# Output projection: token rows made by VectorE in 32x32 blocks straight from PSUM, in place of TensorE transposes

### What does this kernel compute?

```python
mix = jnp.concatenate([o_a * silu(g_a), o_b * silu(g_b)], axis=-1)   # (320, 4096)
h = x + jnp.einsum('btm,md->btd', mix, w_out)                        # w_out (4096, 4096)
y = rmsnorm(h, final_g)                                              # row by row
```

### What was edited?

The four banks of the sums become one PSUM tensor `main` of four banks. When a half is done, VectorE transposes its sums from there in blocks of 32 x 32 into `rows_` (token rows, in a part of `keep` that is free by then): 16 instructions for each half, in three parts of 6, 5 and 5 behind three successive low-part splits. Each instruction takes 32 partitions of PSUM and 2 x 3 x 32 or 2 x 2 x 32 elements of each (the third set of tokens has only 64 rows). The copies to `stg`, the 12 transposes of each turn, `last_turn` and the semaphore `f_t` are gone; the residual adds `rows_` in place of `wide`. In the last part the third token set adds up in a bank of `wide` in place of bank 0, and the wait in front of it is gone.

```diff
-        bank = [root.enter_context(nc.psum_tensor(f"bank{i}", [P, 512], F32)) for i in range(4)]
+        main = root.enter_context(nc.psum_tensor("main", [P, 4 * 512], F32))
+        bank = [main[:, 512 * i:512 * i + 512] for i in range(4)]
...
                     else:
-                        dve.wait_ge(stored[half], 16 * quad0)
-                        dve.wait_ge(turned, q)
-                    for n_ in range(2):
+                        turned(dve, half, 0)
+                    for n_ in range(0 if turned else 2):
...
-                        else:
-                            copy = nc.vector.tensor_copy(stg[half][:, n_, :], sums)
-                    copy.then_inc(evac[half], 1)
+                    if turned is None:
+                        copy.then_inc(evac[half], 1)
...
+            rows_ = keep[:, D:D + 3 * 4 * P].rearrange("p (i n) -> p i n", i=3)
...
-            SETS = (2, 3, 0)
+            SETS = (bank[2], bank[3], sbank[0])
+            PIECES = [(a, j) for a in range(4) for j in range(4)]
+            PART = (6, 5, 5)
+
+            def turn_part(dve, half, part):
+
+                at_ = sum(PART[:part])
+                for a, j in PIECES[at_:at_ + PART[part]]:
+                    sets = 3 if 32 * j < N_S else 2
+                    src = main[32 * a:32 * a + 32, 2 * half * 512:(2 * half + 2) * 512].rearrange("p (n i t) -> p n i t", n=2, i=4)
+                    dst = rows_[32 * j:32 * j + 32, :, half * HB:half * HB + HB].rearrange("p i (n c) -> p n i c", n=2)
+                    ins = nc.vector.transpose(dst[:, :, 0:sets, 32 * a:32 * a + 32], src[:, :, 0:sets, 32 * j:32 * j + 32])
+                    if (a, j) == PIECES[-1]:
+                        ins.then_inc(evac[half], 1)
...
                     if i == 0:
                         dve.wait_ge(f_x, q * 48 + 48)
-                        dve.wait_ge(f_t, q + 1)
-                    nc.vector.tensor_tensor(cols, sbank[i][0:r, :], cols, ALU.add).then_inc(f_add, 1)
+                        dve.wait_ge(evac[1], q + (segs["out"][4] + 2))
+                    nc.vector.tensor_tensor(cols, rows_[0:r, i, :], cols, ALU.add).then_inc(f_add, 1)
...
             def dve_out_weave(dve, q, j):
+                if j < 2:
+                    turn_part(dve, 1, j + 1)
                 if j == 2:
                     residual(dve, q - 1)
+                if j in (CH, CH + 1):
+                    turn_part(dve, 0, j - CH + 1)
...
                     mm.then_inc(chunk_used if m < CH - 1 else f_prod, 1)
-                    if m == 1:
-                        last_turn(pe)
...
-            def turn(pe, q):
-
-                quad0 = segs["out"][4]
-                pe.wait_ge(evac[0], q + (quad0 + 1))
-                pe.wait_ge(evac[1], q + (quad0 + 2))
-                pe.wait_ge(f_add, q * 3)
-                for i, (c0, r) in enumerate(TT):
-                    for n in range(4):
-                        tr = nc.tensor.transpose(sbank[i][0:r, n * P:(n + 1) * P], stg[n // 2][:, n % 2, c0:c0 + r], ident[:])
-                tr.then_inc(f_t, 1)
-
-            def pe_out_weave(pe, q, j):
-                if j == 2:
-                    turn(pe, q - 1)
```

More of the change, by code:

```diff
@@ L374, in dve_quad @@
                                                            pairs[:, T_P - FREE:LATE, :], AX.X, ALU.add)
-                        elif turned is None:
+                        else:
                             copy = nc.vector.tensor_tensor(stg[half][:, n_, :], sums, rstdB[:], ALU.mult)
-                        else:
-                            copy = nc.vector.tensor_copy(stg[half][:, n_, :], sums)
-                    copy.then_inc(evac[half], 1)
+                    if turned is None:
+                        copy.then_inc(evac[half], 1)
                 if weave:
@@ L1420, in dve_weave @@
                     nc.vector.tensor_scalar(oN, sbank[3][:, 0:HD], st1[:, 2:3], None, ALU.mult).then_inc(e_on, 1)
-            (f_mul, f_hi, f_lo, f_t, f_add, f_sq, f_gq, f_g, f_sum, f_rt, f_rf, f_x, f_prod) = (sem(n) for n in (
-                 "f_mul", "f_hi", "f_lo", "f_t", "f_add", "f_sq", "f_gq", "f_g", "f_sum", "f_rt", "f_rf", "f_x", "f_prod"))
+            (f_mul, f_hi, f_lo, f_add, f_sq, f_gq, f_g, f_sum, f_rt, f_rf, f_x, f_prod) = (sem(n) for n in (
+                 "f_mul", "f_hi", "f_lo", "f_add", "f_sq", "f_gq", "f_g", "f_sum", "f_rt", "f_rf", "f_x", "f_prod"))
             f_y = {e: sem(f"f_y_{e}") for e in ("act", "dve")}
@@ L1579, in dve_gating @@
                     gate_close(dve, NQ - 1, 1, gate)
+                if j in (3 * CH // 2, 3 * CH // 2 + 1):
+                    turn_part(dve, 0, j - 3 * CH // 2 + 1)
             def act_out_weave(act, q, j):
@@ L1596, in last_residual @@
                 cols = y[i][0:r, half_cols(half)]
-                turned = bank[SETS[i]][0:r, 0:HB] if half else sbank[i][0:r, 0:HB]
+                turned = SETS[i][0:r, 0:HB] if half else rows_[0:r, i, 0:HB]
                 nc.vector.tensor_tensor(cols, turned, cols, ALU.add).then_inc(f_add, 1)
-            def last_turn(pe):
-                pe.wait_ge(evac[0], segs["out"][4] + Z + 1)
-                pe.wait_ge(f_add, 3 * Z)
-                for i, (c0, r) in enumerate(TT):
-                    for n in range(2):
-                        tr = nc.tensor.transpose(sbank[i][0:r, n * P:(n + 1) * P], stg[0][:, n, c0:c0 + r], ident[:])
-                tr.then_inc(f_t, 1)
             def dve_out_weave(dve, q, j):
+                if j < 2:
+                    turn_part(dve, 1, j + 1)
                 if j == 2:
                     residual(dve, q - 1)
+                if j in (CH, CH + 1):
+                    turn_part(dve, 0, j - CH + 1)
             def dve_end_weave(dve, q, j):
@@ L1615, in dve_end_weave @@
                     dve.wait_ge(f_x, 48 * NQ_OUT)
-                    dve.wait_ge(f_t, Z + 1)
+                    dve.wait_ge(evac[0], segs["out"][4] + Z + 1)
                     for i in range(3):
@@ L1637, in set_products @@
                     wh, wl = (w[:, kk, :] for w in weights[m])
-                    sums = bank[SETS[i]][0:r, 0:HB]
+                    sums = SETS[i][0:r, 0:HB]
                     nc.tensor.matmul(sums, XH[:, k, c0:c0 + r], wh, start=m == 0 and kk == 0, stop=False)
@@ L1650, in pe_last_half @@
                     for i in range(3 if m < NOW else 1):
-                        if m == 0 and i == 2:
-                            pe.wait_ge(evac[0], Z + (quad0 + 1))
                         mm = set_products(pe, i, m)
                     mm.then_inc(chunk_used if m < CH - 1 else f_prod, 1)
-                    if m == 1:
-                        last_turn(pe)
                 for i in (1, 2):
@@ L1780, in on_scalar @@
                 act_quad(act, "ga", NQ - 1, then_mix(act_weave, act_mix), gate=gate, open_end=True)
-                act_quad(act, "out", 0, mix_weave(act_mix, act_gating), turned=f_t)
+                act_quad(act, "out", 0, mix_weave(act_mix, act_gating), turned=True)
                 with act.Fori(1, NQ_OUT - 1) as q:
-                    act_quad(act, "out", q, act_out_weave, turned=f_t)
-                act_quad(act, "out", Z, act_end_weave, True, turned=f_t, homes=homes)
+                    act_quad(act, "out", q, act_out_weave, turned=True)
+                act_quad(act, "out", Z, act_end_weave, True, turned=True, homes=homes)
                 act.wait_ge(f_g, NQ_OUT)
@@ L1795, in on_vector @@
                 dve_quad(dve, "ga", NQ - 1, then_mix(dve_weave, dve_mix), gate=gate, open_end=True)
-                dve_quad(dve, "out", 0, mix_weave(dve_mix, dve_gating), turned=f_t, first=True)
+                dve_quad(dve, "out", 0, mix_weave(dve_mix, dve_gating), turned=turn_part, first=True)
                 nc.vector.memset(sq[:], 1.0).then_inc(f_sum, 1)
                 with dve.Fori(1, NQ_OUT - 1) as q:
-                    dve_quad(dve, "out", q, dve_out_weave, turned=f_t)
-                dve_quad(dve, "out", Z, dve_end_weave, True, turned=f_t, homes=homes)
+                    dve_quad(dve, "out", q, dve_out_weave, turned=turn_part)
+                dve_quad(dve, "out", Z, dve_end_weave, True, turned=turn_part, homes=homes)
                 dve.wait_ge(f_gq, 16 * NQ_OUT)
@@ L1819, in on_tensor @@
                 with pe.Fori(1, Z) as q:
-                    pe_quad(pe, "out", q, pe_out_weave)
-                pe_quad(pe, "out", Z, pe_out_weave, stop=CH)
+                    pe_quad(pe, "out", q)
+                pe_quad(pe, "out", Z, stop=CH)
                 pe_last_half(pe)
```

### What does the profiler show before the change?

The page is one execution under the profiler, slowest core; times in us unless marked ns, Lnnn a source line. Parts: engine busy times, 40 slices in busy tenths (PEclk is TensorE's granted clock), DMA queues, the critical chain, the costliest instruction groups (busy, mean ns, idle before and its releaser), DMA issues. The chain is left out here.

```text
span 2126.0 us, 39179 instructions
## 1 busy us (share of the span) xinstructions
PE 2101.1 (99%) x14385; PEld 2001.3 (94%) x14393; DVE 1157.3 (54%) x1393; ACT 743.1 (35%) x925; POOL 406.7 (19%) x568
## 2 busy tenths in 40 slices
PE   8999999999999999999999999999999999999997
PEld 7888888899999999999999999999999999999997
DVE  4554554455555545566786767565555744444344
ACT  5333333332323233333332223333333433333333
POOL 0100000021211010135661102222222411111100
PEclk8999999999999999999999999999999999999999
DMA  6677777755554565666656557777777855555454
GB/s 194 206 207 221 211 217 207 222 157 155 153 156 136 176 188 172 178 193 173 196 186 199 178 149 233 226 226 235 234 232 227 254 174 160 162 165 160 152 157 144
DMA packets 340687, 402.43 MB, mean 189 GB/s; under 512 B 20332, under 2 KB 316460, under 8 KB 340360
## 3 DMA queue, kind: packets, MB, share of 16 engines
q1 hardware_dynamic: 293944, 292.43, 46.8%
q0 software_dynamic: 28688, 89.39, 13.3%
q10 hardware_dynamic: 17984, 19.67, 2.8%
HBM read 374.04 MB, written 31.51 MB: 191 GB/s over the span
## 5 line engine op out<-in xcount | busy, mean ns | idle before, releaser
L244 DVE TENSOR_TENSOR lo<-raw,hi 128x1024 fp32r<-128x1024 f32 (+1 forms) x550 | 700.8, 1278 | 666.7 <-ACT hi L239 666.6
L268 PE MATMUL bank<-XX,hi 128*128 128x320 f32 x3328 | 1051.7, 316 | 5.8 <-DVE lo L244 3.5
L270 PE MATMUL bank<-XX,lo 128*128 128x320 f32 x3328 | 1030.3, 310 | 0.0
L269 PE MATMUL bank<-XX,hi 128*128 128x320 f32 x3328 | 1030.0, 309 | 0.0
L239 ACT ACTIVATE hi<-raw 128x1024 fp32r<-128x1024 f32 (+1 forms) x550 | 575.1, 1052 | 867.5 <-PE bank L270 531.2
L268 PEld LDWEIGHTS bank<-XX,hi 128*128 128x128 f32 x3328 | 626.9, 188 | 15.6 <-issue 8.8
L269 PEld LDWEIGHTS bank<-XX,hi 128*128 128x128 f32 x3328 | 627.0, 188 | 2.1
L270 PEld LDWEIGHTS bank<-XX,lo 128*128 128x128 f32 x3328 | 626.5, 188 | 0.0
L255 PE MATMUL bank<-XX,hi 128*128 128x512 f32 x1024 | 355.7, 392 | 0.0
L256 PE MATMUL bank<-XX,lo 128*128 128x256 f32 x1024 | 286.7, 280 | 0.0
L255 PEld LDWEIGHTS bank<-XX,hi 128*128 128x128 f32 x1024 | 191.5, 187 | 42.3 <-issue 0.2
(11 more groups left out here) (283 smaller groups left out, 1453.9 us busy)
## 6 DMA issues: line engine op xcount, KB each, us to landing
raw<-w_in SPq DMA_DIRECT2D x416, 512.0 KB, 3.9
raw<-w_out SPq DMA_DIRECT2D x128, 512.0 KB, 3.7
deck<-cache_k POOLq DMA_DIRECT2D x64, 256.0 KB, 4.1
projT<-stg ACTq DMA_DIRECT2D x36, 320.0 KB, 2.9
keep<-cache_v POOLq DMA_DIRECT2D x40, 256.0 KB, 3.4
deck<-cache_v POOLq DMA_DIRECT2D x24, 256.0 KB, 3.9
ipg<-cache_idx_k POOLq DMA_DIRECT2D x64, 64.0 KB, 2.5
wp<-w_pool POOLq DMA_DIRECT2D x4, 1024.0 KB, 5.8
```

The costliest lines, as they stand in the source:

```text
L244: nc.vector.tensor_tensor(low, raw[:, slot, :, 0:width], high.bitcast(F32), ALU.subtract).then_inc(lo_ready, 1)
L268: nc.tensor.matmul(sums, wh, XH[:, k, :], start=first, stop=False)
L269: nc.tensor.matmul(sums, wh, XL[:, k, :], start=False, stop=False)
L270: mm = nc.tensor.matmul(sums, wl, XH[:, k, :], start=False, stop=last)
```

### How long did it take before?

| what | value |
|---|---|
| time, median of 3 runs | 2123.09 us (2122.0 to 2129.28) |
| the profiled execution's own time | 2127.56 us |
| its span | 2126.0 us |
| PE (TensorE matmul) busy | 2101.1 us, 99% |
| PEld (TensorE weight load) busy | 2001.3 us, 94% |
| DVE (VectorE) busy | 1157.3 us, 54% |
| ACT (ScalarE) busy | 743.1 us, 35% |
| POOL (GpSimd) busy | 406.7 us, 19% |

### Faster or slower?

New time over old: 0.9963, so close to no change.

The changed kernel takes 2117.25 us (median of 13 runs, 2114.36 to 2121.36), the kernel before 2124.1 us (median of 13, 2121.85 to 2131.09). The ratio is 0.9963 with a 95% interval of 0.9953 to 0.9974: faster by 0.37%, or 7.9 us (5.5 to 10.0 us by the interval); the two medians themselves are 6.9 us apart. The profiled execution took 2120.24 us, its span is 2118.7 us.

A forecast was written before the change was run, and what follows sets the result against it. TensorE was taken to set the pace in the output projection, with VectorE keeping split chunks coming. The sum was 2123.1 - 9.2 (seven turns) - 0.3 (last turn) = 2114 us, range 2110 to 2122.

The forecast's parts named there:

- seven turns of 12 transposes: Output projection, TensorE: removing them was to save about 1.31 us each, 9.2 us in all.
- priced by the distance between starts: TensorE at a turn: 1.61 us between products around it, less 0.30 us for two steps, gives about 1.31 us.
- The last turn: Its six transposes precede a 0.85 us TensorE idle; removal counted as 0 to 0.7 us, 0.3 us in the sum.
- The cost of the blocks: VectorE, output projection: 32 block transposes a quad at 0.3 to 0.4 us, about 11 us; load 30 of 52 us.
- the way to a slower kernel, VectorE pacing the stage: Output projection: at 1.3 us per block transpose, some 9 us more a quad, about 2185 us; slower by over 0.5%: chance 0.08.
- One reading in the forecast: Output projection: one quad was taken as 52 us, TensorE busy throughout and VectorE with 21.16 us of work.
- the price at which VectorE would begin to pace the stage: Output projection: above about 1 us per block transpose, 32 of them and 19 us of other work fill the quad.

### Why was the prediction right, and where its terms ended?

The forecast was 2114 us with a range of 2110 to 2122; 2117.25 us were measured. **The main cause of the gain is the time that seven turns of 12 transposes took in TensorE's queue, 1.31 us for each turn.** The output projection works in quads of 512 output columns, each in two halves; from its first to its last finished half it took 389.31 us before and 380.16 us after, 9.15 us less, and 7 x 1.31 is 9.2.

- **The turns are the gain, and nothing else of the change is.** With only the seven turns left out of the kernel before, the stretch took 380.16 us and the kernel 2116.16 us; with seven sets of the same transposes, which nobody reads or waits for, put back into the changed kernel, 389.32 us and 2123.0 us (the kernel before took 2123.52 us beside them). The removed copies, the removed semaphore and the shorter wait of the residual are worth nothing by themselves.
- **A transpose was priced by the distance between starts.** A transpose's own row says 0.27 us, and 84 of those would have been 23 us; matmuls overlap, and the products on both sides of a turn show that the twelve take 1.31 us together, 0.109 us each. The Trainium skill, page "TensorE: Matmul & The Clock Gate", Part 4 on the transpose mode, names about 275 ns for a 128x128 transpose (bf16) in a kernel. The trace agrees on the duration (0.27 us here, float32), but the time that such a transpose takes from a full queue is 0.109 us.
- **The last turn gave nothing.** The forecast counted 0 to 0.7 us for its six transposes and put 0.3 us into the sum; they measured 0. In the last half TensorE waits for a weight chunk that ScalarE and VectorE still have to split into its high and low parts. That split stands in their queues behind other work, which is released by the last product ahead of the six transposes; from that release to the first product with the late chunk it is 7.15 us before (2088.71 to 2095.86) and 7.14 us after (2081.35 to 2088.49), whatever TensorE does in between. Without the six transposes the wait is 1.49 us, with them put back alone into the changed kernel 0.84 us, and the last residual comes 35.9 us after the last turned half either way.
- **The cost of the blocks was sized well and is hidden.** Forecast were 0.3 to 0.4 us for a block transpose, 11 us a quad and 30 of 52 us of VectorE; measured were 0.346 us, 83.0 us over 7.5 quads (11.1 us a quad) and 32.9 of 56.3 us. A split and six transposes make 1.23 + 2.18 = 3.41 us, under the 3.52 us of a chunk, and from the second finished half on the halves stand 28.16 us apart, which is eight chunks (before the change it was 28.16 and 29.47 us in turn, the longer one with a turn in it). That sum need not even fit: with nearly every block transposed twice, a split and the transposes in front of it take 4.88 us, VectorE works 39.7 of 56.3 us, and the stretch stayed at 380.16 us. The splits run three chunks ahead of the products, and TensorE never had to wait for one there. So the way to a slower kernel, VectorE pacing the stage, was far off.
- **One reading in the forecast was wrong, and it did no harm.** It took 52 us for the length of a quad; that was the length of the window that was read. A quad took 57.6 us, with 23.6 us of VectorE's work. Work and length were short by about the same share, so the load came out right (58% of the time, forecast and measured). Only the price at which VectorE would begin to pace the stage moves: by these rows it is (56.3 - 23.6 + 1.8) / 32 = 1.08 us for a transpose in place of about 1 us, and at 1.3 us it would add 7 us a quad and not 9. Both are estimates, as no run went so far.
- **The instruction's cost could also be estimated.** The Trainium skill, page "VectorE: DVE Perf Modes", section "The TRN2 errata — SBUF-src ops pay a fixed extra latency per instruction", has 120 cycles plus one for each element of a partition for reads from PSUM at 0.96 GHz; an estimate from that page is 0.33 us for 192 elements and 0.26 us for 128. The trace has 0.377 and 0.314 us, 0.05 us more for both, so the measured figures stand.
- **The difference between 9.2 and 7.9 us lies within the measurement.** The interval runs from 5.5 to 10.0 us and holds 9.2. The forecast of 2114 us also started from 2123.1 us, the median of three runs, where 13 gave 2124.1 us. In the two profiles the stages ahead of the output projection ended 1.79 us later after the change. But the changed kernel and three variants of it, which do the same work up to there, reached the first finished half at 1692.64 us and, with the seven sets put back, the last six put back and the blocks doubled, at 1689.78, 1688.17 and 1687.73 us, against 1690.85 us before: kernels with the same work differ there by 4.9 us. Two parts of it can be named. TensorE's wait for the first loads of the tokens was 1.8 us before and 4.0 us after. Its wait for another load between 1110 and 1125 us was 2.5 us before, 4.8 us after and 4.4 us with the seven sets put back; in the other two variants TensorE waited 2.1 us for VectorE there instead. Whether a fraction of a microsecond there is owed to the change isn't settled by these runs, with one profile of each kernel.

### What carries over to other kernels?

When one engine's queue is full and another has room, work that only rearranges data was worth exactly its place in the full queue here; read that from the starts on both sides of it. Check each removed piece for a wait just behind it: where the full engine will stand idle anyway, as in the last half here, taking work off it gives nothing. The engine that takes the work over may be far less efficient at it (1.31 us of TensorE became 11.1 us of VectorE in each quad, 9.3 us more once the dropped copies are taken off), as long as it finds room in total and the pieces that the full engine waits for are made far enough ahead. Here the work was cut into three parts between those pieces; how it would go uncut was not tested.

### What did the runs show of the hardware that was not expected?

A block transpose on 32 partitions cost about as much for its elements of a partition as a copy on all 128: 128 elements took 0.314 us and 192 elements 0.377 us, and an estimate that goes on in a line to 320 elements gives 0.50 us, where the copy of 320 elements on 128 partitions took 0.486 us. The number of partitions of a transpose was not varied. As an instruction takes only 32 of the 128 partitions here, emptying a half takes 5.7 us (2.18 + 1.75 + 1.78) against 0.89 us for the two copies. The Trainium skill, page "VectorE: DVE Perf Modes", section "The three transpose paths", says that VectorE turns 32x32 blocks only; the change makes a full turn of them by placing block (a, j) at (j, a) with the output's partitions and columns.

Two transposes of the same piece of PSUM, one behind the other and written to different tensors, cost less than two lone ones: in the kernel with doubled blocks, VectorE's timeline shows

```profile
1955.24 0.37 DVE L1486 STREAM_TRANSPOSE stg<-main 32x192 f32<-32x192 f32 x1 [1.20 <-PE main L271]
1955.55 0.33 DVE L1487 STREAM_TRANSPOSE keep<-main 32x192 f32<-32x192 f32 x1
...
1958.55 0.33 DVE L1487 STREAM_TRANSPOSE keep<-main 32x192 f32<-32x192 f32 x1
1958.89 1.23 DVE L245 TENSOR_TENSOR lo<-raw,hi 128x1024 fp32r<-128x1024 f32 x1
```

Twelve transposes in 3.65 us, 0.30 us each, where six in a row into one tensor took 2.18 us, 0.36 us each. Whether the repeated source or the change of the output tensor does it was not tested.
